# Expert 0 and 1 get their slots first, layer 1's first norm is fed token tile by token tile, and the input turns go first, in a two-layer backbone with experts

**Profile.** The page is one execution under the profiler, slowest core; times in us unless marked ns, Lnnn a source line. Parts: engine busy times, 40 slices in busy tenths (PEclk is TensorE's granted clock), DMA queues, the critical chain, the costliest instruction groups (busy, mean ns, idle before and its releaser), DMA issues.

```text
span 2301.3 us, 33912 instructions
## 1 busy us (share of the span) xinstructions
PE 2031.5 (88%) x13865; PEld 1600.2 (70%) x13865; DVE 1253.3 (54%) x1777; ACT 1034.1 (45%) x1394; POOL 380.2 (17%) x371
## 2 busy tenths in 40 slices
PE   5899879999988999789999739999998997899995
PEld 3686444458876887577777528786788996777774
DVE  1475102255444434458888553935554655688885
ACT  2334322332144323437777533273324444677772
POOL 3165000003230000011111110910132000111110
PEclk9899979779999999879999959998999997899997
DMA  8436676500002432159999925562000672899994
GB/s 264 117 109 155 214 222 194 175 1 2 3 2 74 86 97 92 55 186 380 392 393 392 317 93 98 103 137 55 2 3 2 145 185 92 285 389 369 383 393 170
DMA packets 248304, 392.81 MB, mean 171 GB/s; under 512 B 8046, under 2 KB 131204, under 8 KB 248048
## 3 DMA queue, kind: packets, MB, share of 16 engines
q1 hardware_dynamic: 232512, 339.76, 46.5%
q0 software_dynamic: 14640, 48.00, 5.9%
q10 hardware_dynamic: 1024, 3.22, 0.4%
HBM read 369.85 MB, written 21.10 MB: 170 GB/s over the span
## 4 chain that ended last, share of the span: by engine, by line
PE 68%; DMA 13%; DVE 9%; ACT 5%; issue 4%; POOL 0%; SPq 0%; DVEq 0%; POOLq 0%; ACTq 0%
PE bank L828 34%; DMA W<-in_moe_w_gate_dram 8%; PE bank L812 3%; PE bank L1340 3%; DVE W_R L2271 3%; PE bank L1342 2%; PE bank L1341 2%; PE bank L1053 2%; PE bank L1074 2%; PE bank L1153 2%; PE bank L1158 2%; PE bank L846 2%; DMA W<-in_w_ada_dram 1%; PE bank L854 1%; PE bank L961 1%
## 5 line engine op out<-in xcount | busy, mean ns | idle before, releaser
L828 PE MATMUL bank<-T_R 128*128 128x512 f32 (+1 forms) x1792 | 526.5, 361 | 57.1 <-DVE T_R L1900 30.8
L2271 DVE TENSOR_TENSOR W_R<-W,T_R 128x2048 fp32r<-128x2048 f32 x192 | 430.6, 2287 | 16.4 <-ACT T_R L1785 15.0
L1785 ACT ACTIVATE T_R<-W 128x2048 fp32r<-128x2048 f32 x192 | 367.3, 1918 | 134.9 <-DMA W<-in_moe_w_gate_dram 58.4
L828 PEld LDWEIGHTS bank<-T_R 128*128 128x128 f32 x1792 | 334.1, 195 | 109.5 <-issue 45.2
L828 PE MATMUL bank<-T_R,W_R 128*128 128x512 f32 (+1 forms) x1088 | 386.0, 355 | 0.0
L828 PEld LDWEIGHTS bank<-T_R,W_R 128*128 128x128 f32 x1088 | 211.8, 195 | 27.9 <-issue 1.2
L1340 PE MATMUL bank<-T_R 128*128 128x512 f32 x512 | 207.3, 405 | 19.8 <-DVE W_R L2271 19.8
L812 PE MATMUL bank<-C,T 128*128 128x128 f32 (+2 forms) x731 | 122.8, 308 | 95.1 <-DVE T L2402 39.7
L1342 PE MATMUL bank<-T_R 128*128 128x512 f32 x512 | 201.7, 394 | 0.0
L1341 PE MATMUL bank<-W_R,T_R 128*128 128x512 f32 x512 | 201.4, 393 | 0.0
L812 PEld LDWEIGHTS bank<-C,T 128*128 128x128 f32 (+2 forms) x731 | 94.2, 157 | 150.9 <-DVE T L2402 40.5
(11 more groups left out here) (265 smaller groups left out, 3230.2 us busy)
## 6 DMA issues: line engine op xcount, KB each, us to landing
W<-in_w_in_dram SPq DMA_DIRECT2D x64, 1024.0 KB, 11.1
W<-in_moe_w_gate_dram SPq DMA_DIRECT2D x64, 1024.0 KB, 8.8
W<-in_moe_w_up_dram SPq DMA_DIRECT2D x64, 1024.0 KB, 8.5
W<-in_moe_w_down_dram SPq DMA_DIRECT2D x64, 1024.0 KB, 7.9
W<-in_w_ada_dram SPq DMA_DIRECT2D x48, 1024.0 KB, 10.1
y_rows<-T POOLq DMA_DIRECT2D x32, 512.0 KB, 6.5
W<-in_w_out_dram SPq DMA_DIRECT2D x8, 1024.0 KB, 5.2
W<-in_w_branch_na_dram SPq DMA_DIRECT2D x4, 1024.0 KB, 5.1
```

The lines of the kernel that those rows point to most:

```text
L828: last = mm(bank[b][:, TOK - w_:TOK], a_, r_, start=(k == 0), stop=(k == n - 1))
L1785: sc.activation(flat(hi_exp(C_, q)), flat(w_view(C_, 4)), ACT.Copy).then_inc(s_hi, 1)
L2271: ve.tensor_tensor(flat(lo_view(C_, 4)), flat(w_view(C_, 4)), flat(hi_exp(C_, q)), ALU.subtract).then_inc(s_lo, 1)
```

**Starting point.**

| | before |
|---|---|
| median of three runs | 2302.26 us (2296.84 to 2309.46) |
| the profiled execution's own time | 2302.97 us |
| its span in the trace | 2301.3 us |
| TensorE matmuls busy | 2031.5 us, 88% |
| VectorE busy | 1253.3 us, 54% |
| ScalarE busy | 1034.1 us, 45% |
| GpSimd busy | 380.2 us, 17% |
| mean over the DMA engines | 171 GB/s |
| chain that ended last: TensorE, DMA, VectorE, ScalarE | 68%, 13%, 9%, 5% |
| 0 to 68 us: TensorE busy, DMA share, granted TensorE clock | 30.35 us, 0.87, 0.93 |
| 940 to 985 us (norm and ranking of layer 0) | 31.75 us, 0.24, 0.85 |
| 985 to 1015 us (one-hots and first gather) | 21.82 us, 0.18, 0.54 |
| 1015 to 1300 us (experts of layer 0) | 275.29 us, 1.03, 1.00 |
| 1340 to 1382 us (end of layer 0, norm of layer 1) | 21.59 us, 0.03, 0.58 |
| 1927 to 1970 us (norm and routing of layer 1) | 25.89 us, 0.18, 0.54 |

**Reference program.**

```python
for l in range(DEPTH):                              # DEPTH = 2
    sh1, sc1, g1, sh2, sc2, g2 = split(silu(c) @ w_ada[l] + b_ada[l], 6)   # and the same of c_ctx for the context
    h = rms_norm(x, norm_mix_g[l]) * (1 + sc1) + sh1
    y = hybrid_mixer(h, hc, w_in[l], ...)           # h @ w_in, three mixers, gates, @ w_out
    x = x + g1 * y
    h = rms_norm(x, norm_ffn_g[l]) * (1 + sc2) + sh2
    x = x + g2 * grouped_moe(h, w_router, router_bias, moe_w_gate[l], moe_w_up[l], moe_w_down[l])
    # the context tokens the same with their own modulation, in layer 0 only
# grouped_moe: scores = sigmoid(h @ w_router); the best of 4 groups, its 2 best experts; weights = scores / their sum
#              sum over the two: weight * ((silu(h @ w_gate[e]) * (h @ w_up[e])) @ w_down[e])
```

**Patch.** Six things are changed together.

- At the start TensorE turns the input rows ahead of all modulation products; the third and fourth modulation pairs come after the mean of squares. ScalarE squares ahead of the modulation copies.
- In the first tile of the input projection the 16 products with the high part of H come first, by the high parts as they come, and the 8 with its low part last.
- Between the layers ScalarE squares half a token tile of X as soon as VectorE has added the experts' outputs, and TensorE takes the mean for one token tile at a time.
- The high and low parts of expert chunks 0 and 1 are made during the last tiles of the output projection; those of chunks 2 and 3 come later in the routing.
- Four turns of H come ahead of the scores, in four banks where two were used (T_HROW moves from tile 24 to tile 0).
- Three one-hots are in flight where two were. The slots of experts 0 and 1 are read out on their own after three one-hots, and their gathers wait for these alone; TensorE takes the slot products of experts 7 to 15 between the half tiles of expert 0. VectorE makes the return indices, and after them expert 1's first low parts (chunk_lo 4, 5 and 6), behind the first hidden tile.

Where the routing of layer 0 overflows a capacity, a path that these inputs don't take, the norm is redone; those lines and the semaphores' names are left out, and bodies that only moved are cut to their first line.

```diff
         T_R = nc.alloc_sbuf_tensor_at("T_R", [P, NT, TOK], F32R, offset=t_at)
-        onehot = nc.alloc_sbuf_tensor_at("onehot", [P, 2, TOK], F32R, offset=t_at + 4 * TOK * T_ONEHOT)
+        onehot = nc.alloc_sbuf_tensor_at("onehot", [P, 3, TOK], F32R, offset=t_at + 4 * TOK * T_ONEHOT)
         C = sb("C", [P, NCONST])
...
                 pool.wait_ge(e["hrd"], 16 * (NTT - e["t0"] // P))
-                pool.wait_ge(e["rd"].sem, e["rd"]["slots"])
+                pool.wait_ge(e["rd"].sem, e["rd"]["slots01"])
                 def gather_x(x_):
                     pool.indirect_dma_start(T[:, T_XROW + 2 * (x_ % 2):T_XROW + 2 * (x_ % 2) + 2, :].rearrange("p a b -> p (a b)"), None,
                                             h_rows[l], bass.IndirectOffsetOnAxis(ap=slot_tok[:, x_:x_ + 1], axis=0)).then_inc(e["xg"][x_ % 2], 16)
                 gather_x(0)
                 gather_x(1)
+                pool.wait_ge(e["rd"].sem, e["rd"]["slots"])
                 for x_ in range(N_EXPERTS):
...
-            pe.wait_ge(setup_act.sem, setup_act["silu_c"])
-            for p in range(2):
-                ada_pair(p, p)
-            pe.wait_ge(s_const, 16)
-            for p in range(2):
-                ada_turn(p, 2, 8 * p)
             pe.wait_ge(s_xin, 16 * NTT)
...
                 m_.then_inc(setup_pe.next(f"x{k}"), 1)
-            for p in range(2, 4):
-                ada_pair(p, p % 2)
+            pe.wait_ge(setup_act.sem, setup_act["silu_c"])
+            for p in range(2):
+                ada_pair(p, p)
+            pe.wait_ge(s_const, 16)
+            for p in range(2):
+                ada_turn(p, 2, 8 * p)
...
                     pe.wait_ge(setup_dve.sem, setup_dve["x7"])
-                mean_square("n1", bank[3], full)
                 if l == 0:
+                    mean_square("n1", bank[3], full)
                     pe.wait_ge(s_rows, 16 * 10 * DEPTH)
                     for i in range(2 * DEPTH):
                         rows_, n = ((rows_a, RA_N), (rows_b, RB_N))[i % 2]
                         tp(bank[4 + i][:, 0:n], rows_[i // 2]).then_inc(setup_pe.next(f"rows{i}"), 1)
                     for p in range(2, FIRST_PAIRS):
+                        ada_pair(p, p % 2)
+                    for p in range(2, FIRST_PAIRS):
                         ada_turn(p, 2, 8 * p)
                     last_in.clear()
                     pe.wait_ge(ada_act.sem, ada_act[("mod", FIRST_PAIRS - 1)])
+                def h_parts(n_):
+                    k = n_ // 2 if n_ < 2 * KT else n_ - 2 * KT
+                    if n_ >= 2 * KT:
+                        pe.wait_ge(e["lo"].sem, e["lo"][("h", k)])
+                    elif n_ % 2 == 0:
+                        hi_line = e["hip" if by_pool("h", k) else "hi"]
+                        pe.wait_ge(hi_line.sem, hi_line[("h", k)])
...
                         for m in range(2):
-                            tile(U, 12, i, 2 * s + m, three(lambda k: hi_[:, k, P * m:P * m + P], lambda k: lo_[:, k, P * m:P * m + P],
-                                                            lambda k: T_R[:, T_H_HI + k, cols], lambda k: T_R[:, T_H_LO + k, cols], KT),
-                                 lambda k: pe.wait_ge(e["lo"].sem, e["lo"][("h", k)]) if s + m == 0 else None)
+                            pairs = three(lambda k: hi_[:, k, P * m:P * m + P], lambda k: lo_[:, k, P * m:P * m + P],
+                                          lambda k: T_R[:, T_H_HI + k, cols], lambda k: T_R[:, T_H_LO + k, cols], KT)
+                            if s + m == 0:
+                                pairs = [p_ for n_, p_ in enumerate(pairs) if n_ % 3 < 2] + pairs[2::3]
+                            tile(U, 12, i, 2 * s + m, pairs, h_parts if s + m == 0 else None)
                 K += SPLIT_IN
...
+                def h_turned(n_):
+                    tt, hf = divmod(n_, 2)
+                    if n_ >= t0 // 64 + 4:
+                        pe.wait_ge(e["hrc"].sem, e["hrc"][n_ - 4] - t0 // 64)
+                    for i in range(4):
+                        last = tp(bank[(6, 7, 2, 3)[n_ % 4]][:, P * i:P * i + P], H[:, 4 * hf + i, P * tt:P * tt + P])
+                    last.then_inc(e["hr"].sem, 1)
+                for n_ in range(t0 // 64, t0 // 64 + 4):
+                    h_turned(n_)
                 pe.wait_ge(e["ra"].sem, e["ra"]["sig"])
                 for tt in range(t0 // P, NTT):
                     last = tp(bank[4][:, 16 * tt:16 * tt + 16], T[0:16, T_ONEHOT, P * tt:P * tt + P])
                 last.then_inc(e["rp"].next("scores"), 1)
-                for n_ in range(t0 // 64, 2 * NTT):
-                    tt, hf = divmod(n_, 2)
-                    if n_ >= t0 // 64 + 2:
-                        pe.wait_ge(e["hrc"].sem, e["hrc"][n_ - 2] - t0 // 64)
-                    for i in range(4):
-                        last = tp(bank[6 + n_ % 2][:, P * i:P * i + P], H[:, 4 * hf + i, P * tt:P * tt + P])
-                    last.then_inc(e["hr"].sem, 1)
+                for n_ in range(t0 // 64 + 4, 2 * NTT):
+                    h_turned(n_)
                 pe.wait_ge(e["rd"].sem, e["rd"]["comb"])
...
-                for x_ in range(N_EXPERTS):
+                def slots_of(x_):
                     pe.wait_ge(e["oh"].sem, e["oh"][x_])
                     for tt in range(t0 // P, NTT):
-                        last = mm(bank[4][:, 4 * x_:4 * x_ + 4], onehot[:, x_ % 2, P * tt:P * tt + P], pair[:, tt, x_, :],
+                        last = mm(bank[6 if x_ < 2 else 4][:, 4 * x_:4 * x_ + 4], onehot[:, x_ % 3, P * tt:P * tt + P], pair[:, tt, x_, :],
                                   start=(tt == t0 // P), stop=(tt == NTT - 1))
                     last.then_inc(e["ohp"].next(x_), 1)
-                pe.wait_ge(e["rd"].sem, e["rd"]["ov"])
+                pe.wait_ge(e["hrc"].sem, 2 * NTT - t0 // 64)
+                for x_ in range(3):
+                    slots_of(x_)
                 mm(bank[5][:, 256:257], cm("ones"), mx[:, 0, 0:1], start=True, stop=True).then_inc(e["rp"].next("flag"), 1)
+                for x_ in range(3, 7):
+                    slots_of(x_)
                 def rows_turned(x_, x0):
                     i = x0 % 2
                     pe.wait_ge(e["xg"][i], x_ * 8 + (8 * (x0 - i) + 16))
-                    if x0 == 0:
-                        pe.wait_ge(e["hrc"].sem, 2 * NTT - t0 // 64)
-                    else:
+                    if x0:
                         pe.wait_ge(e["xcd"], x_ + (e["n16"] + x0))
                     for hf in range(2):
                         for k in range(4):
                             last = tp(bank[2 + hf][:, P * k:P * k + P], T[:, T_XROW + 2 * i + hf, P * k:P * k + P])
                         last.then_inc(e["xt"], 1)
+                def half_tile(x_, i, c0, up, c_):
+                    xt, xt_lo = (T_R[:, t_ + 2 * i:t_ + 2 * i + 2, :].rearrange("p a (k s) -> p (a k) s", k=4) for t_ in (T_XT, T_XT_LO))
+                    C_ = q + c0 + 2 * up + c_
+                    pe.wait_ge(s_lo, x_ * 6 + (K + c0 + 2 * up + c_ + 1))
+                    w_hi, w_lo = hi_exp(C_, q), lo_view(C_, 4)
+                    for k in range(4):
+                        mm(bank[up][:, :], xt[:, 4 * c_ + k, :], w_hi[:, k, :], start=(c_ + k == 0), stop=False)
+                        mm(bank[up][:, :], xt[:, 4 * c_ + k, :], w_lo[:, k, :], start=False, stop=False)
+                        last = mm(bank[up][:, :], xt_lo[:, 4 * c_ + k, :], w_hi[:, k, :], start=False, stop=(c_ + k == 4))
+                    last.then_inc(e["used"], 1)
                 def first_tiles(x_, i, c0, up):
...
                     for c_ in range(2):
+                        half_tile(x_, i, c0, up, c_)
...
                 rows_turned(0, 1)
+                for c_ in range(4):
+                    half_tile(0, 0, 0, c_ // 2, c_ % 2)
+                    for x_ in range(7 + 3 * c_, 10 + 3 * c_) if c_ < 3 else ():
+                        slots_of(x_)
                 pe.wait_ge(e["rd"].sem, e["rd"]["flag"])
-                pe.wait_ge(e["xcd"], e["n16"] + 1)
-                first_tiles(0, 0, 0, 0)
-                first_tiles(0, 0, 0, 1)
                 body(0, 0)
...
+                def mean_of_tokens(tt):
+                    e_, cols = ev[l + 1], slice(P * tt, P * tt + P)
+                    pe.wait_ge(e_["n1sq"].sem, e_["n1sq"][2 * tt + 1])
+                    for k in range(KT):
+                        last = mm(bank[3][:, cols], cm("ones"), T[:, k, cols], start=(k == 0), stop=(k == KT - 1))
+                    if tt == NTT - 1:
+                        last.then_inc(e_["n1ms"].next("ms"), 1)
                 for n_ in range(2 * (NTT - t0 // P)):
...
                     last.then_inc(e["bt"].sem, 1)
+                    if l < DEPTH - 1 and n_ % 2 and n_ > 1:
+                        mean_of_tokens(n_ // 2 - 1)
+                if l < DEPTH - 1:
+                    mean_of_tokens(NTT - 1)
...
                         high(q + s, T_HI_IN, N_HI_IN)
```

(156 more changed lines are left out.)

**Outcome.** The kernel now needs 1.0% less time.

| | after |
|---|---|
| median of six runs | 2274.20 us (2264.86 to 2282.24); before, six runs: 2298.53 us |
| ratio to before | 0.9897, 95% interval 0.9876 to 0.9918; 23.7 us of 2298.53 |
| the profiled execution's own time | 2268.65 us |
| its span in the trace | 2266.9 us |
| TensorE, VectorE, ScalarE, GpSimd busy | 2019.1 (89%), 1250.4 (55%), 1034.4 (46%), 380.1 us (17%) |

So single differences between the two traces are read with care, and the sizes come from the timed runs. All gains are taken from the ratios, which differ a little from the differences of the medians (here 24.3 us).

What follows compares the result with a forecast made beforehand. Outside four places of short, serial waits, the kernel was taken as bound by TensorE or, among the experts, the weight stream. 9 + 11 + 6 + 4 = 30 us; 2302 − 30 = 2272 us, 8 times in 10 between 2254 and 2291.

Steps and rivals of the forecast that it cites:

- The start: Kernel start: turns and squares leave the chain, the mean stays, low parts of H give 1 to 2 us; 9 us taken.
- Between the layers: Between the layers: mean products shrink to the last token tile's, mean ready after ScalarE's splits; 11 us with later low parts.
- Routing: Routing: gathers start 19 and 13 us earlier; after losses, 6 us kept in layer 0 and 4 in layer 1.
- The slot products between the half tiles of expert 0: Routing: nine experts' slot products stand between expert 0's half tiles, costing about 8 and 5 us.
- The stop of TensorE: Routing: expert 1's first low part comes only after first hidden tile and return indices; estimated 5 us stop of TensorE.
- the rival: Experts, low parts first: weight stream alone sets the end, stop costs nothing; within 3 us of changed kernel, ratio near 0.989.
- strongest way to a slower end: Stop and interleaving cost more per layer than early gather brings, start stays load-bound: about 2315 us; slower by over 0.5%, 0.04.

**Why the prediction came out right, and which of its steps did not.**

By the ratio, 0.9897 (interval 0.9876 to 0.9918), the change makes the kernel 23.7 us faster; the medians are 2298.53 and 2274.20 us. 2272 us with a gain of 30 us was forecast. The main cause is the routing: with the routing part alone the kernel was 11.9 us faster than before. Layer 1's norm alone gave 5.5 us, the start alone 3.4; the sum, 20.8 us, agrees with the whole within the intervals. That the time lies 2 us from the forecast is in part luck: the gain was missed by 6.3 us, with two terms too large and one slightly too small, and the kernel before ran 3.7 us below the 2302.26 us from which the forecast subtracted.

**The start: forecast 9 us, measured 3.4 (0.2 to 6.9); the step that failed most.** The forecast had the turns of the input rows and the squares leave the chain of waits, done while the first modulation weights land, and the mean stay in it. It came out the other way: the mean left, and the turns (6.14 us) and the squares (4.26) stand in the chain, about 15 us earlier than before. What the forecast did not follow is what stands behind them. TensorE turns the rows from 22.11 to 28.3 us, ScalarE squares from 29.60 to 33.86, and only then copies the second modulation pair, so that pair is turned by 37.74, no earlier than before (34.25 to 37.75). The turn frees a place of the weight ring; the load into it lands at 56.19, at 56.86 in the kernel before, and ScalarE's split of that chunk stands in its list ahead of H's modulation. The modulation starts at 58.03 against 61.73 before. The first tile then starts 6.6 us earlier, but runs at the pace of H's parts, and the first block ends 4.5 us earlier. Over all kernels run it ends at 194.2 to 197.9 us with this start and at 199.5 to 200.5 without, 4.1 us between the means. With the start's part alone the same load (19.77 us) stood in the chain. The freed time met the next load, which the change didn't bring forward.

**Between the layers: forecast 11 us, timed 5.5 and 6.** Feeding the norm token tile by token tile takes the mean (9.63 us) from its place behind ScalarE's weight splits, as forecast: the root follows them at once. The stretch from the last store of expert rows to the end of layer 1's first block is 115 to 119 us in the three kernels with the new norm and 125 to 128 in the four without, 10.1 us between the means (116.4 and 126.5). Not all of that is the norm's. Up to the landing of the last gather of expert outputs the three kernels are ahead by 1.7 us on average (32.2 and 33.9), in a part that the norm doesn't touch and that varies by 3.3 us among the other four. From that landing on, the four take 92.4 to 92.9 us and the three 82.9 to 85.6, which makes 8.4 us. In two of the three, some mean products of the earlier token tiles stand in the chain between the last turns (4.6 and 5.2 us). And about 2 us come back at the end of the program, where TensorE stands for 1.75 to 2.17 us ahead of the last turns in just the kernels with the new norm. So 6.4 us are left, close to what was timed: alone the norm gave 5.5 us (interval 2.3 to 8.7), and taking it back from the changed kernel cost 6. The step's mechanism was right and its size too large.

The 2 us lie in a branch: TensorE's queue takes 3.4 to 3.9 us there, to jump over a body that isn't run, in the three kernels and 0.4 to 0.5 us in the four others, though the body is the same. The Trainium skill, "Runtime: NRT & Kernel Launch", section "Instruction fetch mechanics", says that a taken branch to code that isn't at hand waits for its fetch. That sentence fits, but no run here shows that it is the fetch.

**Routing: forecast 6 + 4 us, measured 11.9.** The mechanism was right, and one of its sizes was not. The gather of expert 0 starts about 21 us earlier in layer 0 and 14 in layer 1, after what came before is taken off; forecast were 19 and 13. Most of it is lost again before the weight stream runs: the third pair of weight loads goes out 36.7 us after the gather against 24.7 before, in layer 1 33.2 against 24.5. The forecast had two causes for this, and both are in the trace. The slot products between the half tiles of expert 0, forecast about 8 and 5 us, are three groups of 1.23 us in layer 0 and of 0.56 in layer 1, together 3.7 and 1.7. The stop of TensorE behind VectorE's first hidden tile and return indices, forecast 5 us, is 4.9 us in layer 0 and 4.7 in layer 1 (from 1941.29 to 1945.98). By the stretches from the output projection's end to the last store of expert rows, the routing gave 8.6 us in layer 0 (means of three kernels each, 357.5 and 366.0 us) and 6.5 in layer 1 (346.5 and 353.0), 15.1 together, where the timed run has 11.9 (interval 8.0 to 15.8). Both terms of the forecast, 6 and 4 us, were a little small. No run takes the parts of the routing (moved splits, earlier turns of H, early slots) apart.

The stop cost more than its length. In the 5.1 us after it the granted clock was 0.51, the lower of TensorE's two levels (1.2 of 2.4 GHz), and 12 products took about 0.43 us each instead of 0.23: another 2.4 us. With the slot products and the stop itself that makes 11.0 of the 12 us lost in layer 0. The Trainium skill, "TensorE: Matmul & The Clock Gate", section "HAM oscillation — how this bites in real kernels", says that waits in TensorE's work let its clock fall and that the next products pay for it; the trace agrees, with 0.51 behind the stop and 1.00 in the window after that. With expert 1's first low parts ahead of the hidden tile and the return indices behind, TensorE ran on at a clock of 1.00, the third pair of loads went out 29.6 us after the gather, and the kernel took 2260.73 us, a ratio to before of 0.9846 against 0.9897: 11.7 us, by an estimate from the two intervals 5 to 19. The two stretches up to the last stores of expert rows were 10.8 us shorter together, which agrees. So the rival, that the experts' weight stream sets the end whatever TensorE does ahead of it, falls: the stream starts when TensorE releases its first chunks, and follows it.

The forecast's strongest way to a slower end, that stop and interleaving cost more than the early gather brings, did not come true: they took about 12 of 21 us in layer 0. The other half of that way, a start that stays bound by its loads, did.

**What to carry to other kernels.**

A transfer-bound loop with a ring, like the experts' weight stream here, still begins when its consumer releases the first chunks, so earlier start-up work is worth what arrives at the release of the last prefetched chunk, not what arrives at the first instruction of the loop: follow the loads' issues, not the gather. When work is pulled forward in one engine's list, look at what is now in front of the next thing that another engine waits for; here, two low parts put ahead of one elementwise product on VectorE, and the return indices put last, were worth 11.7 us, where the whole change gave 23.7. And freed time at a kernel's start goes into the next load that is in order behind it, unless that load is freed too.

**What the runs showed of the hardware.**

The DeltaNet stage of layer 0 (one of the three mixing branches), which no kernel changed, took 285 us in one profiled execution and 294 in another. Busy times by window follow, of the kernel with the start alone and of that with the norm alone; columns: window, its us, busy us of PE, PEld (TensorE's weight loads), DVE, ACT and POOL, granted TensorE clock, DMA share, GB/s:

```profile
389.00:674.00 285.00, 265.08 (x3203) 198.17 (x3201) 126.36 (x370) 80.61 (x195) 47.17 (x56) 0.88 0.12 39
```

```profile
396.00:690.00 294.00, 274.28 (x3202) 205.16 (x3200) 126.07 (x370) 80.62 (x195) 47.17 (x56) 0.85 0.12 37
```

VectorE and ScalarE do the same work in the same time; TensorE's differs with the granted clock, 0.88 against 0.85. In the chain of the second kernel 16 small products of one source line and one shape take 3.45 us in layer 0, at a granted clock of 0.54, and 1.98 in layer 1, at 1.00:

```profile
593.43 3.45 PE bank L1097 x16
...
1680.27 1.98 PE bank L1097 x16
```

So in this stage of short products and waits the clock was not the same in two executions, and TensorE's busy time differs by 9.2 us with it: more than two of the three parts of this change are worth each. Why it fell more often in one of them, no run here shows. The branch near the end that took 3.4 to 3.9 us in three kernels and 0.4 to 0.5 in four, over the same body, was not expected either.
